# Upward feed-forward tiles: a gate and a value column tile share two half-contraction weight tiles

## What was changed

A weight tile of the upward product now holds 128 gate columns and 128 value columns for half of the contraction, so the two tiles of a pair are its two halves in the contraction. TensorE works on the gate bank and the value bank in turn, from matmul to matmul, and both banks are complete after the second half. VectorE's first read of a pair waits for the second half, and the wait that frees the banks is taken once per pair. The total of the norm follows the first pair. Number of matmuls, tiles and bytes are as before.

```diff
+def two_column_tiles(w, g):
+    cols = list(range(g * P, g * P + P)) + list(range(FF + g * P, FF + g * P + P))
+    return [column_tile(w[half * 4 * P:(half + 1) * 4 * P], cols) for half in range(2)]
...
+    def up_pair(pe, weights, two, parts, norm):
+        for half in range(2):
+            w = weights.next(pe)
+            for k in range(4 * half, 4 * half + 4):
+                if norm:
+                    norm.part_ready(pe, k)
+                at = (k - 4 * half) * 2 * P
+                for n, (wp, up_) in enumerate(((0, 1), (1, 0), (0, 0))):
+                    for v in range(2):
+                        mm = pe.matmul(two[v][:, :], w[wp][:, at + v * P:at + v * P + P], parts[k][up_], start=(k == 0 and n == 0),
+                                       stop=(k == KC - 1 and n == 2))
+            mm.then_inc(sem("tile_done"), 1)
...
 # first block, TensorE
-                for s in range(2 * FC):
-                    if s >= 4:
-                        pe.wait_ge(sem("up_ready"), s - 3)
-                        pe.wait_ge(sem("conv"), 6 * ((s - 4) // 2) + 1 + s % 2)
-                    dense(pe, weights, banks[s % 4][:, :], u_tail, norm=u2 if s == 0 else None)
-                    if s == 0:
+                for g in range(FC):
+                    if g >= 2:
+                        pe.wait_ge(sem("up_ready"), 2 * g - 2)
+                        pe.wait_ge(sem("conv"), 6 * (g - 2) + 2)
+                    up_pair(pe, weights, [banks[2 * g % 4], banks[2 * g % 4 + 1]], u_tail, u2 if g == 0 else None)
+                    if g == 0:
                         u2.total(pe, banks[7][:, :], cst("ones"))
...
 # first block, VectorE
-                        dve.wait_ge(sem("tile_done"), ffn + s + 1)
+                        dve.wait_ge(sem("tile_done"), ffn + 2 * g + 2)
...
 # second block, TensorE
-                for s in range(2 * FC):
-                    if s >= 4:
-                        pe.wait_ge(sem("hidden"), (s - 4) // 2 + 1)
-                    dense(pe, weights, banks[s % 4][:, :], u_all, norm=hf if s == 0 else None)
-                    if s == 0:
+                pe.wait_ge(sem("x_crossed"), 4)
+                for g in range(FC):
+                    if g >= 2:
+                        pe.wait_ge(sem("hidden"), g - 1)
+                    up_pair(pe, weights, [banks[2 * g % 4], banks[2 * g % 4 + 1]], u_all, hf if g == 0 else None)
+                    if g == 0:
                         hf.total(pe, banks[6][:, :], cst("ones"))
...
 # second block, VectorE
-                    dve.wait_ge(sem("tile_done"), ffn + 2 * g + 1)
+                    dve.wait_ge(sem("tile_done"), ffn + 2 * g + 2)
                     if g >= 2:
                         dve.wait_ge(sem("silu"), g - 1)
                     dve.tensor_tensor(tmp[:, 2 + g % 2, :], banks[2 * g % 4][:, :], rs[:, :], ALU.mult).then_inc(sem("gate_scaled"), 1)
```

More of the change, by code:

```diff
@@ L97, in pack_first @@
         for g in range(FC):
-            for base in (0, FF):
-                tiles.append(column_tile(w_up[l], list(range(base + g * P, base + g * P + P))))
+            tiles += two_column_tiles(w_up[l], g)
         for c in range(KC):
@@ L200, in pack_second @@
         for g in range(FC):
-            for base in (0, FF):
-                tiles.append(column_tile(w13[l], list(range(base + g * P, base + g * P + P))))
+            tiles += two_column_tiles(w13[l], g)
         for c in range(KC):
```

## What the kernel has to compute

```python
def conv_ffn(u, w_up, conv_w, conv_b, w_down):          # first block
    up = u @ w_up
    pad = jnp.pad(up, ((0, 0), (CONV_W - 1, 0), (0, 0)))
    conv = conv_b + sum(pad[:, j:j + length] * conv_w[j] for j in range(CONV_W))
    gate, val = jnp.split(conv, 2, axis=-1)
    return (jax.nn.gelu(gate, approximate=True) * val) @ w_down

    h = rms_norm_2(x, g_ffn[l])                         # second block
    a1, a3 = jnp.split(h @ f_w13[l], 2, axis=-1)
    x = x + (jax.nn.silu(a1) * a3) @ f_w2[l]
```

## Baseline

| what | before |
|---|---|
| median of 3 runs | 3838.3 us |
| profiled execution, its time | 3836.16 us |
| profiled execution, its span | 3834.4 us |
| mean granted TensorE clock | 0.913 of full speed |
| TensorE matmul busy | 3375.4 us (88%) |
| VectorE busy | 1994.3 us (52%) |
| GpSimd busy | 1579.5 us (41%) |
| ScalarE busy | 1304.7 us (34%) |
| HBM read | 260.46 MB |

### Its profile

The page is one execution under the profiler, slowest core; times in us unless marked ns, Lnnn a source line. Parts: engine busy times, 40 slices in busy tenths (PEclk is TensorE's granted clock), DMA queues, the critical chain, the costliest instruction groups (busy, mean ns, idle before and its releaser), DMA issues. The chain is left out here.

```text
span 3834.4 us, 39229 instructions
## 1 busy us (share of the span) xinstructions
PE 3375.4 (88%) x14568; PEld 2595.7 (68%) x14568; DVE 1994.3 (52%) x2828; ACT 1304.7 (34%) x2043; POOL 1579.5 (41%) x876
## 2 busy tenths in 40 slices
PE   8997799999999779999996668899999676889999
PEld 6673478877767357887775635578888563557887
DVE  3954547722395454773278754443317876444321
ACT  3335333323333533332332145432223214443221
POOL 4542345545554234554553122334444312233444
PEclk8997799999899789999998778899999877889999
DMA  3130133332222012333331001123332100112333
GB/s 108 61 94 1 34 94 95 98 99 94 66 64 87 1 39 89 98 99 97 94 100 44 1 6 39 55 88 99 90 108 89 44 1 17 37 57 84 98 94 105
DMA packets 73742, 265.10 MB, mean 69 GB/s; under 512 B 8656, under 2 KB 9168, under 8 KB 73168
## 3 DMA queue, kind: packets, MB, share of 16 engines
q1 hardware_dynamic: 73552, 262.59, 22.4%
HBM read 260.46 MB, written 2.10 MB: 68 GB/s over the span
## 5 line engine op out<-in xcount | busy, mean ns | idle before, releaser
L359 POOL TENSOR_TENSOR low<-raw,high 128x1024 fp32r<-128x1024 f32 x482 | 1168.6, 2426 | 1329.7 <-ACT high L350 1309.6
L373 PE MATMUL bank<-slot_r,high 128*128 128x512 f32 (+1 forms) x3316 | 1331.7, 402 | 150.1 <-POOL low L359 32.6
L374 PE MATMUL bank<-slot_r,low 128*128 128x512 f32 (+2 forms) x3636 | 1433.7, 394 | 0.0
L375 PE MATMUL bank<-slot_r,high 128*128 128x512 f32 (+2 forms) x3636 | 1430.6, 393 | 0.0
L373 PEld LDWEIGHTS bank<-slot_r,high 128*128 128x128 f32 x3316 | 635.2, 192 | 324.1 <-issue 109.2
L350 ACT ACTIVATE high<-raw 128x1024 fp32r<-128x1024 f32 x482 | 507.2, 1054 | 933.5 <-PE bank L375 832.6
L374 PEld LDWEIGHTS bank<-slot_r,low 128*128 128x128 f32 (+1 forms) x3636 | 694.9, 191 | 152.6 <-issue 9.9
L375 PEld LDWEIGHTS bank<-slot_r,high 128*128 128x128 f32 (+1 forms) x3636 | 694.3, 191 | 149.6 <-issue 0.5
L1414 DVE SCALAR_TENSOR_TENSOR tmp<-padded,small,tmp 128x512 f32<-128x512 f32 x176 | 210.0, 1252 | 0.0
L668 PE MATMUL bank<-const,tmp 128*128 128x128 f32 x432 | 103.9, 354 | 96.5 <-POOL tmp L773 65.5
L1845 PE MATMUL bank<-slots 64*128 64x128 f32 x1024 | 118.3, 370 | 65.8 <-DVE PT L1788 65.8
(11 more groups left out here) (290 smaller groups left out, 3965.8 us busy)
## 6 DMA issues: line engine op xcount, KB each, us to landing
raw<-w SPq DMA_DIRECT2D x482, 512.0 KB, 3.6
slots<-x_in SPq DMA_DIRECT2D x4, 512.0 KB, 6.4
slots<-mem_in SPq DMA_DIRECT2D x2, 1024.0 KB, 4.8
out<-slots SPq DMA_DIRECT2D x8, 256.0 KB, 4.5
const<-const_in SPq DMA_DIRECT2D x1, 1073.5 KB, 10.5
padded<-p_in SPq DMA_DIRECT2D x2, 512.0 KB, 4.5
tmp<-masks_in SPq DMA_DIRECT2D x1, 512.0 KB, 11.3
small<-small SPq DMA_DIRECT2D x2, 231.5 KB, 2.5
```

What stands on the lines that cost most here:

```text
L359: pool.tensor_tensor(self.low[:, t % PARTS, :], self.raw[:, t % RING, :], self.high[:, t % PARTS, :].bitcast(F32), ALU.subtract).then_inc( ...
L373: pe.matmul(acc, lhs[0], rhs[1], start=first, stop=False)
L374: pe.matmul(acc, lhs[1], rhs[0], start=False, stop=False)
L375: return pe.matmul(acc, lhs[0], rhs[0], start=False, stop=last)
```

## Expected

TensorE was taken to set the pace in the upward tiles. The terms 10.6 (second block's end) + 2.8 (first block's end) - 2 (start) gave about +11 us, so 3849 us, range 3832 to 3858.

## On the chip

About level: a run takes 0.2% more time than it did.

| what | before | after |
|---|---|---|
| median of 20 runs each | 3838.49 us | 3845.92 us |
| ratio, 95% interval | | 1.002 (1.0014 to 1.0027) |
| profiled execution, span | 3834.4 us | 3843.2 us |
| mean granted TensorE clock | 0.913 | 0.914 |
| TensorE matmul busy | 3375.4 us | 3368.3 us |

The change costs 7.4 us. The busy times say nothing about it: TensorE and VectorE are even a little less busy. The rows on the wait do: TensorE's wait for the last hidden part, the last split product of gate and value, is longer by 1.33 us in each of two layers of the first block and by 5.1 us in each of two of the second, 12.9 us in all. The last two rows show how much of it is left when the downward product is through: 0.69 and 0.52 us in the first block, 3.45 and 3.46 us in the second, 8.1 us in all.

A forecast was written before the change was run, and what follows sets the result against it.

The forecast's parts named there:

- The end of the second block's stage: Second block, last pair: gate work moves behind the last matmul; wait 2.2 to about 7.5 us, +5.3 us in two layers.
- The end of the first block's stage: First block, before the downward product: two gate bank reads, about 0.7 us each, lengthen the 7.6 us wait, +1.4 us twice.
- The middle of the second block's stage: Second block, between pairs: a 4.8 us chain feeds the half tile due 5.4 us later; no or very small stall.
- The start: First pair of the stage: twice the work per normalised part fills some of 5.3 us of waits; gain 1 us per layer.
- The strongest way to a faster kernel: Upward matmuls: alternating banks saves 6 ns on each of 4224, 25 us, giving 3824 us; chance of faster 0.13.

## Afterwards

### Why the prediction was right

The forecast was 3849 us, slower; the measured median is 3845.92 us. The main cause of the loss is the longer wait ahead of the downward product: two half tiles that both feed both banks make gate and value of a pair end together, and in the last pair the work on the gate no longer runs under the value's matmuls. TensorE's wait there rose from 2.24 to 7.35 us per layer of the second block and from 7.63 to 8.96 us per layer of the first. With the late reading of the gate alone, put on the kernel before, the kernel took 3851.04 us, 12.4 us more; with the last pair alone undone in the changed kernel it took 3837.38 us, the level of before (3838.65 us).

The direction and the path were right; the size was too large. The measured change is 0.19%, with an interval of 0.14 to 0.27%, so it lies at the border between two of the forecast's outcomes, "within 0.2%" (chance 0.26) and "slower" (0.61), and the runs don't decide between them.

*The end of the second block's stage, forecast +5.3 us per layer, to a wait of about 7.5 us.* Right: the wait went from 2.24 to 7.35 us, +5.1 us. The parts were named rightly too: scaling, SiLU, a weight split and the previous tile's stretched subtraction, 2.41 us long, stand ahead of the product. With that subtraction moved ahead of the gate's wait, the wait was 5.36 us.

*The end of the first block's stage, forecast +1.4 us per layer.* Right for the wait: 7.63 to 8.96 us, +1.33 us. The two reads of the gate's bank, which take 1.26 us there before the value's first read, moved behind the last matmul. But the forecast took the longer wait for lost time, and half of it came back: from the first upward to the last downward matmul the layers are only 0.69 and 0.52 us longer. In the first 10 us of the downward product the granted clock was 0.83 after and 0.76 before, since more of the low clock passed while TensorE waited. How much comes back is not fixed: with the late gate alone the downward products of the two layers took 122.27 and 123.18 us, where they took 122.89 and 123.07 us before.

*The middle of the second block's stage, forecast to just fit.* Right: the 10.88 us of a pair are those of before, with no wait of TensorE, though VectorE's reading of the gate now starts half a pair later.

*The start, forecast 1 us gained per layer.* This term was too small: it is 1.9 us, from the stage's length with the late gate alone (257.75 us) and with the whole change (255.87 us). The reason given, that twice the matmuls per normalised part fill the waits for these parts while a new wait for a weight half appears, is seen (5.3 us became 2.0 us, and 3.2 us of the new kind appeared), but by those numbers nothing would be gained. The idle time stayed and the clock rose: 1.00 in the first 20 us of the stage where it was 0.86 and 0.62 before. At the lower clock matmuls start 0.43 us apart in place of 0.23 us. The forecast counted waits and left out at which clock the matmuls between them run. That the clock makes up the 1.9 us is read from these rows; no run held the idle time and changed the clock alone.

With the measured terms the sum is 2 x 5.1 (second block's end) + 1.2 (both layers of the first block, as far as it is left behind the downward product) + 2 x 0.2 (second block's downward product) - 2 x 1.9 (start) = 8.0 us, where the forecast had 11; both errors, the start too small and the first block's end too large, point the same way. Measured from first upward to last downward matmul the four layers lose 8.1 us. The spans of the two profiled executions differ by 8.8 us and the medians by 7.4 us, inside an interval of 5.4 to 10.4 us (0.0014 and 0.0027 of 3838.5 us). The remaining difference of 1 us can't be resolved: parts of the program that the change doesn't touch differ between single executions by more (636.06 us before and 638.60 us after, from the end of the first block's last downward product to the second block's first upward matmul).

*The strongest way to a faster kernel, a shorter matmul when banks alternate.* It did not happen: 10.87 and 10.88 us per 48 matmuls, and with the alternation taken out of the changed kernel a pair took 10.88 us and the kernel 3847.20 us.

The stretched subtraction is a VectorE operation with two SBUF inputs beside GpSimd's weight subtraction: 0.69 us alone, 2.41 us when GpSimd's began 0.47 us earlier, and it ended 0.54 us after GpSimd's (2755.48 + 2.41 = 2757.89 against 2755.01 + 2.34 = 2757.35). The Trainium skill, "SBUF — State Buffer", section "SBUF: two separate sides", says that such a VectorE operation and a GpSimd operation that reads SBUF take a shared port pair as an exclusive lock, and that the one that starts second blocks until the first has finished; the trace agrees by these numbers.

That the banks go round is meant to let the reading of one run under the matmuls of the next, which is what the gate's reading lost in the last pair. The Trainium skill, "Perfetto Trace Analysis", section "Matmuls", gives this as the reason to rotate independent groups through the banks; the trace agrees, with 2.24 us of wait where the gate's bank was read under the value's matmuls and 7.35 us where it was not.

### What to carry to other kernels

Two results that finish together finish both at the later time: before interleaving accumulations, look at the last pair, where no next work covers the chain behind it, and list what stands in every engine's queue ahead of the operation that releases the next stage. A delay of half a tile that is free in the steady state is paid once per stage, here in waits that were 1.3 to 5.1 us longer, and keeping the old order for the last pair alone brought the kernel back to its former time. When work is moved into waits, read the granted clock beside the idle time: equal idle time at a higher clock went with a gain of 1.9 us. And measure what a longer wait costs at the end of the stage behind it: of 1.33 us of longer wait 0.5 to 0.7 us was left.

### What the runs showed of the hardware

- Neighbouring matmuls into the same bank and into alternate banks follow each other at the same pace: 48 of 128x512 in 10.87 us, 10.88 us and, with twelve in a row into one bank, 10.88 us.
- At the same idle time in total (5.3 and 5.2 us) the granted clock differed: with waits of 0.9 to 1.8 us ahead of every three matmuls it fell to 0.86 and 0.62 over two stretches of 10 us; with six matmuls per part and three waits of 0.62 to 1.08 us it stayed at 1.00 over as long, and fell to 0.83 in the stretch with a wait of 2.57 us.
- During the 7.6 to 9.0 us wait ahead of the first block's downward product the granted clock fell from 1.00 to 0.50, and the first matmuls behind it ran 0.43 us apart: in the first layer ten of them behind 7.63 us of wait, seven behind 8.96 us.
- A 128x512 subtraction of VectorE with two SBUF inputs takes 0.69 us alone and 2.41 to 2.48 us when GpSimd's 128x1024 subtraction began before it. GpSimd's own then takes 2.34 to 2.40 us. The next one, which begins while VectorE's is still running, takes 2.85 us (with the one before it 5.21 us in the row at 2602.70 us).
